# Expert stages: the next expert's first gate product taken ahead of the last down product

**Profiler page.** How to read it: one execution, slowest core, us unless ns; L and a number is a source line. 1 busy time by engine, 2 the same in 40 slices (tenths; PEclk the granted TensorE clock), 3 DMA queues, 4 the chain that set the end, 5 groups by cost and what they waited for, 6 DMA issues and landing times.

```text
span 1947.3 us, 26876 instructions
## 1 busy us (share of the span) xinstructions
PE 1797.3 (92%) x10949; PEld 1637.0 (84%) x10949; DVE 1290.9 (66%) x1132; ACT 997.5 (51%) x870; POOL 271.6 (14%) x411
## 2 busy tenths in 40 slices
PE   6989499989899999999989899999988999999996
PEld 6979399878788898888968799998966899888885
DVE  4526388765568888888856354444525788898885
ACT  4364133243456666766634243333363766766663
POOL 4726766510000000000000000000020000000000
PEclk9999699989989999999999899999998999999998
DMA  8616387854469999898944045445513799999992
GB/s 293 196 46 210 110 285 237 289 190 161 142 205 333 316 333 324 318 315 316 326 152 130 1 173 173 162 152 177 180 66 109 260 330 317 322 323 321 326 335 107
DMA packets 241494, 441.09 MB, mean 227 GB/s; under 512 B 5968, under 2 KB 205680, under 8 KB 239360
## 3 DMA queue, kind: packets, MB, share of 16 engines
q1 hardware_dynamic: 235456, 414.63, 61.6%
q0 software_dynamic: 5952, 25.22, 4.0%
HBM read 426.06 MB, written 13.76 MB: 226 GB/s over the span
## 4 chain that ended last, share of the span: by engine, by line
PE 83%; DVE 7%; POOL 4%; ACT 3%; issue 1%; DMA 1%; DVEq 0%; POOLq 0%; SPq 0%; ACTq 0%
PE PS L283 23%; PE PS L285 23%; PE PS L284 23%; DVE wlo L335 3%; PE PS L1379 2%; PE PS L1424 1%; PE PS L1117 1%; PE PS L1389 1%; PE PS L1154 1%; DMA s_tables<-g_out 1%; PE PS L1400 1%; PE PS L1402 1%; PE PS L472 1%; DVE h L430 1%; PE PS L587 1%
## 5 line engine op out<-in xcount | busy, mean ns | idle before, releaser
L335 DVE TENSOR_TENSOR wlo<-raw,whi 128x3072 fp32r<-128x3072 f32 (+3 forms) x279 | 855.4, 3073 | 284.7 <-ACT whi L328 283.6
L328 ACT ACTIVATE whi<-raw 128x3072 fp32r<-128x3072 f32 (+3 forms) x279 | 708.4, 2540 | 421.3 <-PE PS L285 420.5
L283 PE MATMUL PS<-wlo,hT_hi 128*128 128x384 f32 (+3 forms) x1936 | 634.3, 328 | 11.8 <-DVE hT_lo L1631 2.8
L284 PE MATMUL PS<-whi,hT_lo 128*128 128x384 f32 (+3 forms) x1936 | 627.7, 324 | 0.0
L285 PE MATMUL PS<-whi,hT_hi 128*128 128x384 f32 (+3 forms) x1936 | 627.6, 324 | 0.0
L283 PEld LDWEIGHTS PS<-wlo,hT_hi 128*128 128x128 f32 x1936 | 367.4, 190 | 24.0 <-DVE wlo L335 6.9
L284 PEld LDWEIGHTS PS<-whi,hT_lo 128*128 128x128 f32 x1936 | 367.6, 190 | 3.6 <-issue 0.7
L285 PEld LDWEIGHTS PS<-whi,hT_hi 128*128 128x128 f32 x1936 | 367.4, 190 | 0.3
L283 PE MATMUL PS<-wlo,mhi 128*128 128x512 f32 x352 | 143.3, 407 | 16.4 <-DVE mlo L1644 16.4
L285 PE MATMUL PS<-whi,mhi 128*128 128x512 f32 x352 | 139.3, 396 | 0.0
L284 PE MATMUL PS<-whi,mlo 128*128 128x512 f32 x352 | 139.2, 396 | 0.0
(11 more groups left out here) (345 smaller groups left out, 2158.6 us busy)
## 6 DMA issues: line engine op xcount, KB each, us to landing
raw<-in_moe_w_gate_up SPq DMA_DIRECT2D x96, 1536.0 KB, 7.0
raw<-in_moe_w_down SPq DMA_DIRECT2D x48, 1536.0 KB, 7.1
raw<-in_ffn_w_gate_up SPq DMA_DIRECT2D x28, 1536.0 KB, 7.1
raw<-in_moe_w_gate_up SPq DMA_DIRECT2D x32, 1024.0 KB, 6.1
raw<-in_ffn_w_down SPq DMA_DIRECT2D x14, 1536.0 KB, 6.9
raw<-in_sb_w_qkv SPq DMA_DIRECT2D x12, 1536.0 KB, 7.2
raw<-in_moe_w_down SPq DMA_DIRECT2D x16, 1024.0 KB, 6.1
raw<-s_tables SPq DMA_DIRECT2D x8, 1536.0 KB, 7.2
```

The lines of the kernel that those rows point to most:

```text
L283: pe.matmul(o, sh, mlw, start=start, stop=False, skip_group_check=True)
L284: pe.matmul(o, sl, mh, start=False, stop=False, skip_group_check=True)
L328: act.activation(whi[p0 % SPL][:, 0:n], raw[p0 % RAW][:, 0:n], ACT.Copy).then_inc(hi_done, 1)
L335: dve.tensor_tensor(wlo[p0 % SPL][:, 0:n], raw[p0 % RAW][:, 0:n], whi[p0 % SPL][:, 0:n].bitcast(F32), ALU.subtract).then_inc(lo_done, 1)
```

**Timings so far.**

- median of 3 runs: 1951.18 us (1950.45 to 1952.53)
- the profiled execution: 1948.91 us, its span 1947.3 us
- PE busy: 1797.3 us, 92% of the span
- DVE busy: 1290.9 us, 66%
- ACT busy: 997.5 us, 51%
- of the window 640 to 940 us (first expert stage): DVE in the larger `wlo` splits: 170.6 us, x51, 3355 ns each
- of the same window: ACT in the larger `whi` splits: 144.1 us, x52, 2770 ns each

**Task.**

```python
def swiglu(h, w_gate_up, w_down):
    g, u = jnp.split(h @ w_gate_up, 2, axis=-1)          # 1024 -> 2 x 1408
    return (jax.nn.silu(g) * u) @ w_down                 # 1408 -> 1024

def moe_swiglu(h, w_router, b_router, w_gate_up, w_down):
    ...
    for e in range(N_EXPERTS):
        out = out + gates[:, e:e + 1] * swiglu(hf, w_gate_up[e], w_down[e])
```

**Change tried.** In an expert layer the pieces of each expert but the last are now taken in the order `u0 g1 u1 g2 d0 u2 g3 d1 u3 d2 g0' d3`, where g0' is the gate piece 0 of the next expert; expert 0 has its own g0 ahead of that. The loads, the splits and the products follow this order. On PE the product g0' stands between `turn(3)` and `down(3)`. On ACT and DVE the split of `turn(3)`'s result now stands behind the splits of piece `d2 + 3`, which is u0 of the next expert, and the silu of g0' and the split `g0 + 3` (g1 of the next expert) follow it. The diff, cut to its core (the hunks on the loads follow the same order):

```diff
+def expert_order(e):
+    order = [("g", 0, 0)] if type(e) is int and e == 0 else []
+    order += [(kind, j, 0) for kind, j in ffn_order(len(widths(FE)))[1:-1]]
+    if type(e) is not int or e < NE - 1:
+        order.append(("g", 0, 1))
+    return order + [("d", len(widths(FE)) - 1, 0)]
...
@@ moe_pe, expert
-                pe.wait_ge(ex.glo, 2 * (g + 1))
-                gate_or_up("g", 0)
                 gate_or_up("u", 0)
...
                 down(JE - 2)
                 turn(JE - 1)
+                if not last_e:
+                    pe.wait_ge(ex.glo, 2 * (g + 2))
+                    pe.wait_ge(ex.silu, JE * (g + 1))
+                    gate_or_up("g", 0)
                 down(JE - 1)
...
@@ moe_act, expert (sp_ is split_hi of the piece 3 behind the one named)
+                sp_("u", 0)
...
+                for j in range(1, JE):
...
+                    ahi(j - 1)
+                    if j >= 2:
+                        sp_("d", j - 2)
+                    if j == JE - 1 and not last_e:
+                        used("u", j)
+                        ghi(e + 1)
+                    sp_("u", j)
+                sp_("d", JE - 2)
+                ahi(JE - 1)
+                if not last_e:
+                    used("g", 0)
+                    act.wait_ge(ex.mul, JE * (g + 1))
+                    silu(0)
+                    sp_("g", 0)
                 used("d", JE - 1)
                 act.activation(mo["yhi"][:], psf[:, 2048:3072], ACT.Copy).then_inc(ex.yhi, 1)
...
@@ moe_dve, expert (sp_ is split_lo of the piece 3 behind the one named)
                     if j == JE - 1 and not last_e:
                         glo(e + 1)
-                    if j == JE - 1:
-                        alo(j)
                     sp_("u", j)
...
                 if not last_e:
                     sp_("d", JE - 2)
+                alo(JE - 1)
+                if not last_e:
+                    sp_("g", 0)
                 dve.wait_ge(ex.yhi, g + 1)
```

More of the change, by code:

```diff
@@ L150, in add_moe @@
         for e in range(NE):
-            add_ffn(moe_w_gate_up[m, e], moe_w_down[m, e], FE)
+            down = moe_w_down[m, e]
+            for kind, j, ahead in expert_order(e):
+                c0, cw = GU_E[j]
+                if kind == "d":
+                    pieces.append((down[c0:c0 + cw, :].rearrange("(k p) n -> p k n", p=P), cw // P, D))
+                else:
+                    src = rows(moe_w_gate_up[m, e + ahead], KC)
+                    c0 += FE if kind == "u" else 0
+                    pieces.append((src[:, :, c0:c0 + cw], KC, cw))
     add_sb(0)
@@ L369, in moe_loads, with matrix, expert @@
             b = base[f"moe{m}"]
-            order = ffn_order(len(GU_E))
-            def expert(e, de):
-                for s, (kind, j) in enumerate(order):
+            def matrix(w, e, a0, a1):
+                if type(e) is int:
+                    return w[m, e, a0, a1]
+                return w[m, bass.ds(e, 1), a0, a1].rearrange("a r n -> (a r) n")
+            def expert(e, p0, de):
+                for s, (kind, j, ahead) in enumerate(expert_order(e)):
                     c0, cw = GU_E[j]
                     if kind == "d":
-                        src = moe_w_down[m, e, c0:c0 + cw, :] if type(e) is int else \
-                            moe_w_down[m, bass.ds(e, 1), c0:c0 + cw, :].rearrange("a r n -> (a r) n")
-                        src = src.rearrange("(k p) n -> p k n", p=P)
+                        src = matrix(moe_w_down, e, slice(c0, c0 + cw), slice(None))
                     else:
                         c0 += FE if kind == "u" else 0
[L381 to L387, removed]
+                        src = matrix(moe_w_gate_up, e + ahead, slice(None), slice(c0, c0 + cw))
+                    load_piece(sp, p0 + s, src.rearrange("(k p) n -> p k n", p=P), de)
+            expert(0, b, 0)
+            with sp.Fori(1, NE - 1) as e:
+                expert(e, b + 1, e)
+            expert(NE - 1, b + 1 + MOE_PIECES * (NE - 1), 0)
         def x_ready(eng, n, t):
@@ L712, in numbered @@
             return {key: s for s, key in enumerate(ffn_order(n))}
-        ND, NX = numbered(JD), numbered(len(GU_E))
+        ND = numbered(JD)
         def turn_at(j):
@@ L1344, in moe_split, with body @@
         def moe_split(m, e, s):
-            b = base[f"moe{m}"]
+            b = base[f"moe{m}"] + 1
             return (b + MOE_PIECES * e + s, 0) if type(e) is int else (b + s, e)
+        def body(e):
+            order = expert_order(e)[1:] if type(e) is int and e == 0 else expert_order(e)
+            return {(kind, j): s for s, (kind, j, _) in enumerate(order)}
         def moe_pe(pe, m, n):
@@ L1406, in expert @@
                 g = NE * m + e
+                nx = body(e)
                 def gate_or_up(kind, j):
-                    p, de = moe_split(m, e, NX[kind, j])
+                    p, de = moe_split(m, e, nx[kind, j])
                     w = GU_E[j][1]
@@ L1427, in down @@
                 def down(j):
-                    p, de = moe_split(m, e, NX["d", j])
+                    p, de = moe_split(m, e, nx["d", j])
                     kc = GU_E[j][1] // P
@@ L1469, in moe_pe @@
             turn_tokens(0)
+            b = base[f"moe{m}"]
+            pe.wait_ge(ex.glo, 2 * (NE * m + 1))
+            piece_ready(pe, b)
+            wp = wpiece(b, KC, W)
+            for k in range(KC):
+                last = split3(pe, PS[:, 0, 0:W], at((hT_hi, hT_lo), slice(None), k, slice(0, P)),
+                              at(wp, slice(None), k, slice(None)), k == 0, k == KC - 1)
+            last.then_inc(w_used, 1)
             expert(0, True, False)
@@ new lines, in silu, with ahi @@
+                def silu(j):
+                    w = GU_E[j][1]
+                    act.activation(mo["msg"][:, 0:w], PS[:, 0, 0:w], ACT.Silu).then_inc(ex.silu, 1)
+                def ahi(j):
+                    w = GU_E[j][1]
+                    act.wait_ge(ex.tp, JE * g + j + 1)
+                    act.activation(MHI[j % 2][:, 0:w], PS[:, 3, 0:w], ACT.Copy).then_inc(ex.ahi, 1)
+                sp_("u", 0)
+                act.wait_ge(ex.pt, g + 1)
+                act.activation(mo["put"][:].rearrange("p t s -> p (t s)"), PS[:, 5, 0:L], ACT.Copy)\
+                    .then_inc(ex.put, 1)
@@ new lines, in expert @@
+                for j in range(1, JE):
+                    if j == JE - 1 and not last_e:
+                        gathered(e + 1)
+                    used("g", j)
+                    act.wait_ge(ex.mul, JE * g + j)
+                    silu(j)
+                    sp_("g", j)
+                    ahi(j - 1)
+                    if j >= 2:
+                        sp_("d", j - 2)
+                    if j == JE - 1 and not last_e:
+                        used("u", j)
+                        ghi(e + 1)
+                    sp_("u", j)
@@ L1541, in moe_act @@
             ghi(0)
+            b = base[f"moe{m}"]
+            act.wait_ge(w_used, b + 1)
+            act.activation(mo["msg"][:], PS[:, 0, 0:W], ACT.Silu).then_inc(ex.silu, 1)
+            split_hi(act, b + SPL)
             expert(0, False)
@@ L1647, in expert @@
                 for j in range(JE):
-                    sp_("g", j)
                     if j >= 1:
+                        sp_("g", j)
                         alo(j - 1)
@@ L1653, in expert @@
                     w = GU_E[j][1]
-                    p, de = moe_split(m, e, NX["u", j])
+                    p, de = moe_split(m, e, nx["u", j])
                     dve.wait_ge(w_used, p + 1 + MOE_PIECES * de)
@@ L1680, in moe_dve @@
             glo(0)
+            split_lo(dve, base[f"moe{m}"] + SPL)
             expert(0, True, False)
```

**Estimate beforehand.** The prediction took PE as the bound in the expert stages: 1951 us before, plus 14 x 1.0 us at the expert boundaries and some 2.4 us once, summed as 1951 + 16 = 1967 us, range 1956 to 1979.

**Outcome.** New time over old: 1.0077, so slower.

The changed kernel takes 1965.62 us (median of 4 runs, 1963.81 to 1967.24) against 1950.82 us before (4 runs): 14.8 us more, a ratio of 1.0077 with a 95% interval of 1.0060 to 1.0095. It is slower.

A forecast was written before the change was run, and what follows sets the result against it.

The forecast's parts named there:

- TensorE is the bound and stands still once per expert, for `mlo`: Expert stages, kernel before: PE bounds and waits 1.0 us for `mlo` once per expert, between `turn(3)` and `down(3)`.
- The split of u0' cannot start before the second last down product has ended: ACT and DVE: `whi` frees when `down(2)` ends, about 757.2; ACT takes 2.77 us, DVE 3.31, then `mlo`; `down(3)` starts about 764.0.
- something that could add tenths: On DVE in the same stretch: the lows of the next tokens and the split of d3 can add tenths of a us.
- The wait grows to about 2.3 us: PE ahead of `down(3)`: g0' ends at about 761.7, `down(3)` starts at about 764.0, a wait of 2.3 us instead of 1.0.
- About 1.0 us per boundary at 14 boundaries: Expert boundaries, 7 in each of 2 stages: u0' starts some 1.0 us later at each, 14 us more in all.
- no later waits of TensorE: Rest of each expert: no later waits of PE expected, since DVE idles elsewhere in each expert; no time added.
- 2.4 us once in the last expert of the first stage: There ACT's split of the next stage's piece also stands ahead of `mhi`: some 2.4 us more, once.
- With the split as early as before: Expert end, turn's result split early: the 1.02 us wait and some 0.3 us ahead of g0' would go.
- the way to the other side: Expert end: g0' covers the split of u0', `mlo` is not held back, 14 x 1.35 us go: about 1932 us; faster: 0.10.

**Why the prediction was right.**

The forecast was 1967 us, slower, and 1965.62 us was measured. Some names first: g0' is the next expert's first gate product, which the change moves into the gap of TensorE (PE) ahead of the last down product; u0' and g1' are that expert's next pieces; the turn is the transpose whose result is split into `mhi` on ScalarE (ACT) and `mlo` on VectorE (DVE); `ylo` is the low part of the expert's output, which the scatter needs.

The main cause of the slowdown is the order of the splits on VectorE at the end of each expert: the change filled the gap, but put the small split `mlo`, which the last down product needs, behind the large split of u0'. VectorE began `mlo` at 766.22, 6.3 us after the turn's start; before, it did so 0.8 us after it. An expert took 54.65 us instead of 53.76, and 14 x 0.89 = 12.5 us of the 14.8 are that.

The late `mlo` is what TensorE waits for, but taking it away does not take the whole loss away. With the small split early again, and nothing else changed, the kernel took 1959.3 us beside 1949.4 of the kernel before, and an expert 54.25 us: the scatter then waits 0.87 us for `ylo`, which stands behind the split of g1' on VectorE. With the scatter moved one product later as well, the kernel took 1950.4 us beside 1951.7 before, and an expert 53.54. With the scatter moved and the small split left late, it stayed at 1965.2 us. So the late `mlo` holds the end of the expert first, `ylo` holds it 0.4 us behind, and the loss is gone only when both waits are taken away.

Point by point:

- *TensorE is the bound and stands still once per expert, for `mlo`.* It held: TensorE's busy time did not change (1797.3 and 1798.7 us), and the time went to its waits.
- *The split of u0' cannot start before the second last down product has ended; 2.77 us on ScalarE, 3.31 on VectorE and `mlo` follow.* It held: the last down product was forecast 6.85 us after the turn's start and came 6.84 us after it (759.95 to 766.79). On VectorE the split of the last down piece, d3, of about 2.3 us, ran from 760.70 ahead of that of u0', so that it ended at about 763.0, just when ScalarE had u0' done (762.91): the forecast's sum had nothing for that split, which it named only as something that could add tenths, and that it added none is luck by a narrow margin. The Trainium skill says of ScalarE and VectorE, on the page "TensorE: Matmul & The Clock Gate", section "Architectural detail: the array is 16× 32×32, not 1× 128×128", that "ACT/DVE are strict FIFO". The trace agrees: `mhi` was complete at 763.2, and `mlo` stood 3 us behind the large split that VectorE had ahead of it.
- *The wait grows to about 2.3 us.* Right in sum and not in place: 0.68 us of it lay ahead of g0' and 1.33 ahead of the last down product, 2.0 together. As `mlo` held the last down product anyway, the late start of g0' only moved a part of the wait. g0' started late because VectorE now splits the piece of g0' (3.36 us) where the smaller one of the last down product (2.29 us) had been, and the multiplication and the lows of the next tokens stand behind that. The forecast named those lows only as something that could add tenths.
- *About 1.0 us per boundary at 14 boundaries, and no later waits of TensorE.* An expert took 0.89 us more. No later wait came in these experts, but only because the late `mlo` hid the one for `ylo`.
- *2.4 us once in the last expert of the first stage.* Its wait rose from 1.02 to 2.88 us, by 1.9; the term was a half microsecond too large. ScalarE's split ahead of `mhi` is that of a smaller piece there, 2.12 us, and `mhi` started 2.29 us after the turn's start instead of 0.42. The granted clock fell there in both kernels: over the six us from the scatter on it was 0.58 and 0.86 (three us each) after the change, and 0.76 and 0.67 before, some 0.72 in the mean both times.
- *With the split as early as before, the wait of 1.02 us for `mlo` and the 0.3 us ahead of g0' would go*, and the way to the other side, 1932 us, in which g0' covers the late split and both go. This step failed. With the split early the kernel still took 1959.3 us: 0.68 us ahead of g0' and 0.87 ahead of the scatter stood in the place of the old waits. With the scatter moved too, 0.68 us ahead of g0' and 0.42 at the second turn of the next expert were left, and an expert took 53.54 us, 0.22 less than before and not 1.35. VectorE is busy for 18.3 of the 22 us from 752 on in the changed kernel, and each wait that was taken away showed the next one.

What stays open: whether the wait of 0.68 us ahead of g0' can be taken away as well was not tried, nor was `ylo` put ahead of the split of g1' on VectorE in place of the later scatter. The small split was moved on ScalarE and VectorE together; that VectorE's part alone would do is read from the rows, where `mhi` ends at 763.2 and g0' at 765.5, and no run shows it.

**What to carry to other kernels.**

When work is moved into a gap of the bounding engine, follow what ends the gap through the queues of the helping engines: here 4.2 us of product went into the gap, but the result that ends the gap, `mlo`, was moved from 0.8 to 6.3 us after the turn. Put short results that the bounding engine waits for ahead of long preparations that it needs later. And before a gap's length is counted as gain, look for the next wait behind it: of 1.3 us of waits per expert, 0.2 were gained in the best of these kernels.

**What the runs showed of the hardware.**

A wait can cost more than its length. In the old order of the pieces with the small split late, TensorE waited 6.59 us for `mlo` in an expert. In the 4 us behind that wait the granted clock was 0.50 (1.2 GHz), and 12 matmuls of 512 columns came every 0.43 us instead of every 0.23, 2.3 us on top of the wait. The matmuls behind these, some 5 us after the wait's end, came at full pace again, and from 797 on the clock read 1.00 (2.4 GHz). The Trainium skill gives the two paces on the page "TensorE: Matmul & The Clock Gate", section "Wait — 56ns, not 53.3ns?", as 426.7 and 215.7 ns for 512 columns; the first agrees with the 0.43 us here, while at full clock these matmuls, each with a weight load of its own, came every 0.23 us, a little slower than the page's figure. In the change, with a wait of 0.68 and one of 1.33 us in each expert, the clock stayed at 1.00 over the window 640 to 940.
